# Weight rows stored as four pieces, each piece of all 128 rows together in memory, in an eight-core decoder trunk

## The chip, the cores and the metric

The kernel runs on 8 NeuronCores of one Trainium2 chip. All cores run the same program on their own copies of the inputs; no data passes between them. The metric is device time in microseconds of the slowest core. A profile shows one execution: its span is the time from a core's first instruction to its last, and the measured time is longer than that by what lies around the program.

## What is computed

One layer of a decoder trunk at 256 tokens and width 4096, all in float32. The parts that decide the work are the products with large weights; the attention between them is small.

```
h = rms_norm(x, norm_g)
proj = h @ w_in                      # 4096 x 19504
pool_u, pool_z, q, nsa_z, kc, vc, ks, vs, kw, vw, nsa_g, merge_g = split(proj)
pool_out = pool_mixer(pool_u, pool_w, pool_scale) * silu(pool_z)
...                                  # compressed, selected and sliding-window attention -> o
nsa_out = o * silu(nsa_z)
gm = sigmoid(merge_g + merge_bias)
y = gm[:, :, 0] * (pool_out @ w_pool_up) + gm[:, :, 1] * (nsa_out @ w_nsa_up)
return x + (y @ w_out)               # w_out is 4096 x 4096
```

## The kernel before

A core owns 64 tokens (a quarter of the sequence; `GROUPS` = 4) and one half of the output columns (`HALVES` = 2). Every core reads nearly all weights: only `w_out` is cut in two. So the weights stream through each core once, in one order written out by hand (`CHUNKS`), and everything else hangs on that stream.

A chunk is a tile of weights of 128 rows (the contraction index, one row for each SBUF partition) by 1024 columns. Some carry 512 more columns for keys and values, or 48 for the gates. Two neighbouring chunks make one transfer: 360 transfers `m`, of 2656, 2560 or 2048 float32 words a row. `weights` is one flat array in which the transfers follow each other; inside a transfer, row p of 128 is one run of `PAIRED[m]` words, right behind row p-1. `w_out` is held the same way, as 32 blocks of 128 rows of 2048 words. A transfer's rows are thus contiguous on both sides, in memory and in the SBUF partition.

SyncE issues all of the loads, in the order of m, at line 442. It waits on the semaphore `weights_free` for the place of an earlier transfer: the landing area `raw` is a ring whose places are laid out ahead of time (`PAIR_AT`, `PAIR_FREE`). In the last stage it gets a second area, `raw_late`, where the activations lay before, and more transfers can then be under way. The ring's pairs are reused only after TensorE has multiplied both chunks.

Each landed chunk goes through three engines. ScalarE copies it to a rounded float32r tile `w_hi` (`split_hi`, line 497, after a wait for the landing). VectorE takes the difference `w_lo` = raw - `w_hi`, in place of the raw words (`split_lo`, line 707). TensorE multiplies the activations with `w_hi` and `w_lo` (line 1078; line 1092 for the key and value columns, lines 1059 and 1065 for the pooling branch) and counts `weights_free` up. The compress chunks skip the split (line 1029). Between the chunks, at fixed places of the order, the engines do the normalisation, the attention and the copies out of PSUM.

The two lines that set a transfer's shape are `pair_of` (the place in SBUF: 128 partitions by `PAIRED[m]` words) and `source` (the place in memory). The host code at the end of `kernel` builds `weights` and `w_outs`.

Of the kernel before, what the change touches and what calls it, by code (L numbers as in the profile page):

```python
# [25 lines left out]
P = 128  # L26
# [2 lines left out]
NH = WIDTH // BANK  # L29
KVB = 512  # L30
PAIR = WIDTH + KVB
LANDED = 16
CORES, GROUPS, HALVES = 8, 4, 2
D, T, HD = 4096, 256, 128
KT = D // P
# [65 lines left out]
def stream():  # L101

    def block(kind, b, n):
        return [Chunk(kind, b, kt, None, None, WIDTH, kt == 0, kt == n - 1) for kt in range(n)]

    def beside(first, second, lead=4):

        mixed = first[:lead]
        for a, b in zip(first[lead:], second):
            mixed += [a, b]  # L110
        return mixed + second[len(first) - lead:]

    chunks = []
    for b in range(B_PZ + 1):
        chunks += block("own", b, KT)
    chunks += [Chunk("compress", None, i, None, None, WIDTH, False, False) for i in range(8)]
    for b in [B_PZ + 1] + MERGES[:5]:
        chunks += block("own", b, KT)
    for i in range(2):
        chunks += beside(block("pool_in", B_US[i], KT), block("own", MERGES[5 + i], KT))  # L120
    chunks += block("own", MERGES[7], KT)
    for i in range(2):
        chunks += block("pool", B_PW + i, 4)
    for i in range(4):
        chunks += block("pool_up", B_PUP + i, UT)
    for i in range(4):
        chunks += block("nsa_up", B_NUP + i, UT)
    for i in range(2):
        chunks += block("out", B_OUT + i, KT)


    own = 0
    for c, k in enumerate(chunks):
        if k.kind == "own":
            tile = own // 2
            if own % 2 and tile < KV_BLOCKS * KT:
                k = k._replace(kv=tile // KT, kv_kt=tile % KT, width=PAIR)
            if k.block == B_GATES:
                k = k._replace(width=k.width + GATES)
            chunks[c] = k  # L140
            own += 1
    return chunks


CHUNKS = stream()
# [8 lines left out]
PAIRED = [CHUNKS[c].width + CHUNKS[c + 1].width for c in range(0, N, 2)]  # L154
OUT_AT = START[B_OUT] // 2
assert N % 2 == 0 and START[B_OUT] % 2 == 0
OFFSET = np.cumsum([0] + [P * w for w in PAIRED[:OUT_AT]]).tolist()
# [4 lines left out]
def ring(widths, size):  # L162


    return ring_of(widths, lambda c: [(0, size)])


def ring_of(widths, spans):

    places, free, at, turn = [], [], 0, 0  # L170
    for c, w in enumerate(widths):
        while True:
            lo, hi = spans(c)[turn % len(spans(c))]
            at = max(at, lo) if at <= hi else lo
            if at + w <= hi:
                break
            turn += 1
            at = spans(c)[turn % len(spans(c))][0]
        under = [b for b in range(c) if places[b] < at + w and at < places[b] + widths[b]]
        places.append(at)  # L180
        free.append(max([b + 1 for b in under], default=0))
        at += w

    return places, np.maximum.accumulate(free).tolist()
# [18 lines left out]
PAIR_AT, PAIR_FREE = ring_of(PAIRED, spans)  # L203
PAIR_FREE = [max(free, ACT_FREE_FROM) if m >= ACT_FREE_FROM + 6 else free for m, free in enumerate(PAIR_FREE)]
RAW_AT = [PAIR_AT[c // 2] + (CHUNKS[c - 1].width if c % 2 else 0) for c in range(N)]
HI_AT, HI_FREE = ring([k.width if k.kind != "compress" else 0 for k in CHUNKS], HI_COLS)
assert all(m - free < LANDED for m, free in enumerate(PAIR_FREE))

# [24 lines left out]
def trunk(nc, x_t, x_res, weights, w_out, table, small, out):  # L233
# [7 lines left out]
    def view(name, start, shape, dt=F32):  # L241
        return nc.alloc_sbuf_tensor_at(name, shape, dt, offset=start)

    def sized(name, shape, dt=F32):
        return view(name, region(4 * int(np.prod(shape[1:]))), shape, dt)
# [4 lines left out]
    raw_late = view("raw_late", late_at, [P, ACT_COLS - KEPT_COLS])  # L250
    lo_late = view("lo_late", late_at, [P, ACT_COLS - KEPT_COLS], F32R)
    ring_at = act_at + 4 * RING_FROM
    raw = view("raw", ring_at, [P, RAW_COLS - RING_FROM])
# [45 lines left out]
    s = sized("s", [P, 2, T])  # L299
# [41 lines left out]
    x_landed = [sem(f"x_landed{i}") for i in range(X_PIECES)]  # L341
    raw_landed = [sem(f"raw_landed{i}") for i in range(LANDED)]
    res_landed, out_stored = sem("res_landed"), sem("out_stored")
# [33 lines left out]
    def within(main, late, first, width):  # L377
        if first < ACT_COLS:
            return late[:, first - KEPT_COLS:first - KEPT_COLS + width]
        return main[:, first - RING_FROM:first - RING_FROM + width]  # L380
# [21 lines left out]
    def landed(c):  # L402
        return raw_landed[c // 2 % LANDED], 16 * (c // 2 // LANDED + 1)

    def pair_of(m):
        return within(raw, raw_late, PAIR_AT[m], PAIRED[m])

    def source(m):
        if m < OUT_AT:
            return weights[OFFSET[m]:OFFSET[m + 1]].rearrange("(p w) -> p w", p=P)  # L410
        return w_out[m - OUT_AT]

    def tile_range(b, first):

# [15 lines left out]
    with nc.Block() as block:  # L430

        @block.sync
        def _(sp):
            def load_x(i):
                sp.dma_start(x[:, i * XK:(i + 1) * XK, :], x_t[i]).then_inc(x_landed[i], 16)

            load_x(0)
            sp.dma_start(vec[:], small).then_inc(vec_landed, 16)
            for m in range(N // 2):
                if PAIR_FREE[m]:  # L440
                    sp.wait_ge(weights_free, 2 * PAIR_FREE[m])
                sp.dma_start(pair_of(m), source(m)).then_inc(landed(2 * m)[0], 16)
                if m + 1 < X_PIECES:
                    load_x(m + 1)
                if m == X_PIECES:
                    sp.dma_start(tab[:, 0:C_BAND], table[:, 0:C_BAND]).then_inc(tab_landed, 16)
                    sp.dma_start(tab[0:NEAR, C_BAND:C_END], table[0:NEAR, C_BAND:C_END]).then_inc(band_landed, 16)
                if m == (END[B_LAST_IN] + 16) // 2:

                    sp.wait_ge(weights_free, END[B_LAST_IN] + 1)  # L450
                    sp.dma_start(res[:], x_res).then_inc(res_landed, 16)
            sp.wait_ge(turn_read, B_OUT + 1)
            sp.dma_start(out[:, 0], out_t[:, 0]).then_inc(out_stored, 16)
            for n in range(NH):
                sp.wait_ge(turn_read, LAST_BLOCK + n + 1)
                sp.dma_start(out[:, 1, out_half(n)], out_t[:, 1, out_half(n)]).then_inc(out_stored, 16)
            sp.wait_ge(out_stored, 16 * (1 + NH))
# [556 lines left out]
        def _(pe):  # L1014
# [4 lines left out]
            def multiply(c):  # L1019
# [65 lines left out]
                if k.kv is not None:  # L1085
# [4 lines left out]
                    for t in range(TT):  # L1090
                        for i, (half, w) in enumerate(((0, hi), (1, hi), (0, lo))):
                            m = mm(ps[:, KVBANK + t, :], act[:, k.kv_kt, t * P:(t + 1) * P, half],  # L1092
                                   w[:, WIDTH:PAIR], start=(k.kv_kt == 0 and i == 0),
                                   stop=(k.kv_kt == KT - 1 and i == 2))
# [263 lines left out]
```

## Time and profile before

| | |
|---|---|
| time, median of 3 runs | 1317.18 us (1317.18 to 1319.33) |
| span of the profiled execution, slowest core | 1307.0 us |
| spans of the 8 cores | 1299.9 to 1307.0 us |
| moved by DMA on that core | 435.29 MB, mean 333 GB/s |
| PE, DVE, ACT busy | 89%, 80%, 68% of the span |

The time runs from 1317.18 us to 1319.33 us; the profiled execution's span is some 10 us below the median, and these 10 us lie outside the program. A busy engine is one that executes; the DMA share is the time that packets took on the core's 16 DMA engines, as a share of 16 spans. A packet that waits for memory counts as taking that time, so a DMA share near 100% says that the engines always had a packet, and not that they ran at their own full speed.

### The profile page before, as it was taken

What the parts mean: (1) busy time and instruction counts of PE and PEld (TensorE: products, weight loads), DVE (VectorE), ACT (ScalarE), POOL (GpSimd) and SP (SyncE); (2) the same over time, 40 slices, a digit from 0 to 9 for tenths busy, and PEclk for the clock granted to TensorE, in tenths of its full rate; (3) what the DMA queues carried; (4) which work ended last, traced back from release to release, by engine and by line L of the source; (5) the groups of instructions that cost most, each with busy time, mean ns of one, the idle gap of its engine ahead of it and who ended that gap; (6) DMA issues with size and microseconds to landing.
All of it is one profiled execution on the core that took longest, in us unless ns stands there. A gap on an engine that the chain in (4) does not pass through costs nothing.

```text
span 1307.0 us, 13216 instructions; the slowest of 8 cores (1299.9 to 1307.0 us)
## 1 busy us (share of the span) xinstructions
PE 1157.0 (89%) x5000; PEld 857.1 (66%) x5000; DVE 1040.3 (80%) x927; ACT 892.5 (68%) x913; POOL 14.0 (1%) x14
## 2 busy tenths in 40 slices
PE   4899999989999999999999999998796887887887
PEld 3677776767886777777777766665564655554554
DVE  5768887778588887888888877798798887888877
ACT  5867667667466776767676766677777667676665
POOL 0000000000000000000000000000000000000000
PEclk9999999999999999999999999999999999999989
DMA  9999999999999999999999989999999999999996
GB/s 292 337 311 304 341 348 342 338 344 341 338 331 344 348 336 340 345 340 336 347 340 336 332 311 326 333 345 334 348 318 343 337 341 346 333 348 345 334 344 224
DMA packets 54015, 435.29 MB, mean 333 GB/s; under 512 B 6000, under 2 KB 6464, under 8 KB 7872
## 3 DMA queue, kind: packets, MB, share of 16 engines
q1 hardware_dynamic: 53952, 434.46, 97.7%
q8 instruction: 39, 0.64, 0.2%
q14 instruction: 24, 0.20, 0.1%
HBM read 433.91 MB, written 0.52 MB: 332 GB/s over the span
## 4 chain that ended last, share of the span: by engine, by line
DMA 43%; PE 37%; DVE 9%; ACT 7%; issue 3%; SPq 0%; ACTq 0%; DVEq 0%
DMA raw<-weights 30%; PE ps L1078 19%; PE ps L1092 10%; DVE w_lo L707 7%; DMA raw_late<-weights 6%; ACT w_hi L497 6%; DMA raw<-w_out 4%; PE ps L1065 3%; PE ps L1122 2%; DMA raw_late<-w_out 2%; PE ps L1029 1%; PE ps L1101 1%; DVE lo_late L707 0%; PE ps L1248 0%; DVE s L905 0%
## 5 line engine op out<-in xcount | busy, mean ns | idle before, releaser
L707 DVE TENSOR_TENSOR w_lo<-raw,w_hi 128x1024 fp32r<-128x1024 f32 (+1 forms) x628 | 858.5, 1389 | 216.2 <-ACT w_hi L497 209.9
L497 ACT ACTIVATE w_hi<-raw 128x1024 fp32r<-128x1024 f32 (+1 forms) x628 | 720.6, 1188 | 324.9 <-DMA raw<-weights 282.7
L1078 PE MATMUL ps<-w_hi,act 128*128 128x512 f32 x896 | 304.6, 421 | 72.5 <-DVE w_lo L707 71.5
L1078 PE MATMUL ps<-w_lo,act 128*128 128x512 f32 x896 | 281.9, 396 | 0.0
L1078 PEld LDWEIGHTS ps<-w_hi,act 128*128 128x128 f32 x896 | 154.4, 190 | 156.5 <-DVE w_lo L707 114.3
L1092 PE MATMUL ps<-w_hi,act 128*128 128x512 f32 x768 | 243.6, 398 | 0.0
L1078 PEld LDWEIGHTS ps<-w_lo,act 128*128 128x128 f32 x896 | 169.6, 189 | 39.7
L1092 PEld LDWEIGHTS ps<-w_hi,act 128*128 128x128 f32 x768 | 149.1, 196 | 29.0
L1092 PE MATMUL ps<-w_lo,act 128*128 128x512 f32 x384 | 152.0, 396 | 0.0
L707 DVE TENSOR_TENSOR lo_late<-raw_late,w_hi 128x1024 fp32r<-128x1024 f32 x83 | 97.7, 1221 | 20.2 <-ACT w_hi L497 19.7
L497 ACT ACTIVATE w_hi<-raw_late 128x1024 fp32r<-128x1024 f32 x83 | 83.5, 1053 | 35.7 <-DMA raw_late<-weights 21.1
L1092 PEld LDWEIGHTS ps<-w_lo,act 128*128 128x128 f32 x384 | 75.1, 196 | 14.4
L1065 PE MATMUL ps<-w_hi,act 128*80 128x512 f32 x256 | 72.2, 403 | 11.0 <-DVE w_lo L707 10.6
L1078 PE MATMUL ps<-w_hi,pooled 128*128 128x512 f32 x128 | 46.0, 441 | 21.8 <-DVE pooled L801 11.1
L1078 PE MATMUL ps<-w_hi,nsa 128*128 128x512 f32 x128 | 45.7, 438 | 20.4 <-DVE w_lo L707 13.3
L1078 PE MATMUL ps<-w_hi,y 128*128 128x512 f32 x126 | 46.7, 453 | 19.1 <-DVE w_lo L707 11.7
L1065 PEld LDWEIGHTS ps<-w_hi,act 128*80 128x80 f32 x256 | 36.2, 152 | 38.4 <-DVE w_lo L707 24.3
L1122 PEld LDWEIGHTS ps<-tab,tok 128*128 128x128 f32 x400 | 50.1, 197 | 2.2
L1122 PE MATMUL ps<-tab,tok 128*128 128x64 f32 x400 | 49.0, 277 | 0.0
L1078 PEld LDWEIGHTS ps<-w_hi,y 128*128 128x128 f32 x126 | 20.6, 197 | 40.4 <-DVE w_lo L707 23.2
L1078 PEld LDWEIGHTS ps<-w_hi,pooled 128*128 128x128 f32 x128 | 21.9, 196 | 38.3 <-DVE w_lo L707 22.7
L1078 PEld LDWEIGHTS ps<-w_hi,nsa 128*128 128x128 f32 x128 | 19.9, 188 | 41.3 <-DVE w_lo L707 24.8
(168 smaller groups left out, 656.0 us busy)
## 6 DMA issues: line engine op xcount, KB each, us to landing
raw<-weights SPq DMA_DIRECT2D x176, 1280.0 KB, 15.3
raw<-weights SPq DMA_DIRECT2D x108, 1024.0 KB, 13.3
raw_late<-weights SPq DMA_DIRECT2D x28, 1024.0 KB, 28.2
raw<-weights SPq DMA_DIRECT2D x16, 1328.0 KB, 16.7
raw<-w_out SPq DMA_DIRECT2D x18, 1024.0 KB, 28.8
raw_late<-w_out SPq DMA_DIRECT2D x14, 1024.0 KB, 29.4
x<-x_t SPq DMA_DIRECT2D x8, 512.0 KB, 20.1
res<-x_res SPq DMA_DIRECT2D x1, 512.0 KB, 14.5
```

What stands on the lines that cost most here:

```text
L497: a.activation(w_hi[:, hi_place(c)], raw_of(c), ACT.Copy).then_inc(hi_done, 1)
L707: v.tensor_tensor(lo_of(c), raw_of(c), up(w_hi[:, hi_place(c)]), ALU.subtract).then_inc(split_done, 1)
L1029: m = mm(ps[:, SIDE, n * P:n * P + (KVH + 1) * NC], rows[:, (j - j0) * P:(j - j0 + 1) * P], kb[:, n, j % CMP_STRIDE, :, late:late + NC], s ...
L1065: m = mm(ps[0:NEAR, bank + n, :], act[:, k.kt, 0:NEAR, half], w[:, n * BANK:(n + 1) * BANK], start=(k.first and i == 0), stop=(k.last and ...
L1078: m = mm(ps[:, bank + n, :], st, w[:, n * BANK:(n + 1) * BANK], start=(k.first and part == 0), stop=(k.last and part == 1))
L1092: m = mm(ps[:, KVBANK + t, :], act[:, k.kv_kt, t * P:(t + 1) * P, half], w[:, WIDTH:PAIR], start=(k.kv_kt == 0 and i == 0), stop=(k.kv_kt ...
L1101: m = mm(ps[:, SIDE, :], ones[:], x_sq[:, i % 2, n * BANK:(n + 1) * BANK], start=(i == 0 and n == 0), stop=(i == X_PIECES - 1 and n == XK ...
L1122: m = mm(turned[:, i, :], tok[:, i * P:(i + 1) * P], fold[:, 0:OWN], start=True, stop=True)
```

## The change

Each row of a transfer is cut into `PIECES` = 4 equal runs (664, 640 or 512 words). In memory, run s of all 128 rows now lies together: run 0 of rows 0 to 127, then run 1 of rows 0 to 127, and so on. A row's four runs are therefore 128 runs apart. The host code lays out `weights` and `w_out` so, and the load reads them back with a three-level pattern (row, run, word), so that SBUF holds what it held before. The order, number, sizes in bytes and semaphores of the transfers stay, and so does every instruction of the compute engines.

```
+PIECES = 4
...
     def pair_of(m):
-        return within(raw, raw_late, PAIR_AT[m], PAIRED[m])
+        return within(raw, raw_late, PAIR_AT[m], PAIRED[m]).rearrange("p (s w) -> p s w", s=PIECES)
 
     def source(m):
         if m < OUT_AT:
-            return weights[OFFSET[m]:OFFSET[m + 1]].rearrange("(p w) -> p w", p=P)
-        return w_out[m - OUT_AT]
+            return weights[OFFSET[m]:OFFSET[m + 1]].rearrange("(s p w) -> p s w", p=P, s=PIECES)
+        return w_out[m - OUT_AT].rearrange("s p w -> p s w")
...
-    weights = np.concatenate([np.concatenate([chunk(CHUNKS[2 * m]), chunk(CHUNKS[2 * m + 1])], axis=1).ravel()
-                              for m in range(OUT_AT)])
+    def in_pieces(w):
+        return w.reshape(P, PIECES, -1).transpose(1, 0, 2)
+
+    weights = np.concatenate([in_pieces(np.concatenate([chunk(CHUNKS[2 * m]), chunk(CHUNKS[2 * m + 1])],
+                                                       axis=1)).ravel() for m in range(OUT_AT)])
...
+    w_outs = [np.ascontiguousarray(w.reshape(KT, P, PIECES, -1).transpose(0, 2, 1, 3)) for w in w_outs]
```

## Rows read from the trace of the kernel before

**Rows 1.** The page: its first line, bytes and packets, queues, traffic with memory.
```profile
span 1307.0 us, 13216 instructions; the slowest of 8 cores (1299.9 to 1307.0 us)
DMA packets 54015, 435.29 MB, mean 333 GB/s; under 512 B 6000, under 2 KB 6464, under 8 KB 7872
q1 hardware_dynamic: 53952, 434.46, 97.7%
HBM read 433.91 MB, written 0.52 MB: 332 GB/s over the span
```

**Rows 2.** Stages: length, busy (instructions) of PE, PEld, DVE, ACT, POOL; PEclk, DMA share, GB/s.
```profile
200.00:300.00 100.00, 91.78 (x390) 70.07 (x391) 78.77 (x57) 66.58 (x58) 0.00 (x0) 1.00 1.00 341
400.00:500.00 100.00, 93.25 (x408) 72.84 (x407) 83.20 (x77) 71.55 (x69) 1.92 (x1) 1.00 1.00 342
1100.00:1200.00 100.00, 78.98 (x324) 51.63 (x323) 83.45 (x79) 69.38 (x74) 0.00 (x0) 1.00 1.00 342
1200.00:1307.00 107.00, 84.77 (x316) 55.33 (x316) 82.81 (x76) 67.52 (x70) 0.00 (x0) 0.95 0.89 305
```

**Rows 3.** The chain that ended last, by engine, share of the span.
```profile
DMA 43%; PE 37%; DVE 9%; ACT 7%; issue 3%; SPq 0%; ACTq 0%; DVEq 0%
```

**Rows 4.** Waits: who waited for whom, us in total, times, longest us.
```profile
SPq L442 <- PE ps L1092: 720.3, 191, 11.5
SPq L442 <- PE ps L1078: 380.3, 140, 11.4
ACT w_hi L497 <- DMA raw<-weights: 282.7, 233, 3.2
```

**Rows 5.** DMA issues of the page: count, KB each, median us to landing.
```profile
raw<-weights SPq DMA_DIRECT2D x176, 1280.0 KB, 15.3
raw<-weights SPq DMA_DIRECT2D x108, 1024.0 KB, 13.3
raw_late<-weights SPq DMA_DIRECT2D x28, 1024.0 KB, 28.2
raw<-weights SPq DMA_DIRECT2D x16, 1328.0 KB, 16.7
raw<-w_out SPq DMA_DIRECT2D x18, 1024.0 KB, 28.8
raw_late<-w_out SPq DMA_DIRECT2D x14, 1024.0 KB, 29.4
```

**Rows 6.** DMA of the stretch 100 to 330 us: rows of 10 KiB only.
```profile
DMA packets 8523, 77.64 MB, mean 338 GB/s; under 512 B 945, under 2 KB 945, under 8 KB 945
q1 hardware_dynamic: 8511, 77.48, 98.9%
```

**Rows 7.** DMA of the stretch 1100 to 1200 us: rows of 8 KiB only.
```profile
DMA packets 4694, 34.20 MB, mean 342 GB/s; under 512 B 523, under 2 KB 523, under 8 KB 523
q1 hardware_dynamic: 4689, 34.13, 99.6%
```

**Rows 8.** DMA of the last 5 us: the two stores of 128 rows of 1 KiB.
```profile
DMA packets 288, 0.26 MB, mean 52 GB/s; under 512 B 32, under 2 KB 288, under 8 KB 288
q1 hardware_dynamic: 288, 0.26, 15.2%
```

**Rows 9.** DMA of 860 to 960 us: GB/s in 40 slices of 2.5 us.
```profile
GB/s 338 354 354 351 344 334 341 357 344 338 347 354 324 357 341 344 364 334 298 292 321 321 347 347 331 354 357 341 324 338 354 374 321 347 403 206 292 315 298 331
```

**Rows 10.** DMA of 20 to 45 us: rows of 4 KiB among rows of 10.4 KiB.
```profile
DMA packets 1279, 8.38 MB, mean 335 GB/s; under 512 B 142, under 2 KB 142, under 8 KB 709
q1 hardware_dynamic: 1278, 8.37, 99.3%
```

**Rows 11.** DMA of 58 to 80 us: rows of 10.4 KiB alone.
```profile
DMA packets 776, 7.27 MB, mean 331 GB/s; under 512 B 92, under 2 KB 92, under 8 KB 92
q1 hardware_dynamic: 775, 7.26, 99.7%
```

## The prediction

> **What bounds the kernel now.** I read the page's totals first, then the stages, then the chain and the waits, and last the DMA view of short stretches. The totals: 434.46 MB went through SyncE's queue, and its packets filled 97.7% of the time of 16 DMA engines [rows 1]. The stages say the same without the ends: in three stages of 100 us, early, in the middle and late, the DMA share is 1.00 and the rate 341 or 342 GB/s, while no compute engine is full; PE is busy for 92 to 93 us in the first two but for 79 late, DVE for 79 to 83, ACT for 67 to 72 [rows 2]. The rate does not move when the compute does (PE falls by 14 us of 100, the rate stays), so the stream sets the pace. The chain gives DMA 43% and PE 37% [rows 3], which looks like a shared bound, but SyncE's waits explain that: it waits for PE before most transfers, 720.3 and 380.3 us in total [rows 4], to reuse a place in the ring. That wait costs nothing as long as enough transfers are queued behind the engines. A transfer of 1280 KB takes 15.3 us from issue to landing and one of 1024 KB late 28 to 29 us [rows 5], against 1,310,720 B / 341 GB/s = 3.8 us and 3.1 us of moving: four to nine transfers are under way at any time. And ScalarE, the first user, waits for landings for 282.7 us, 1.2 us at a time [rows 4]. So the time is, to first order, bytes divided by the rate of the 16 DMA engines: 1307.0 us x 97.7% = 1277 us of it, plus about 30 us of start, tail and small gaps. The median of the runs, 1317.18 us, is 10.2 us above the span; I add changes of the span to it.
>
> **What the engines' time is made of.** From 100 to 330 us only rows of 10 KiB move: 8511 packets less 945 small ones (semaphore writes, taken as free) are 7566 rows, in 16 x 230 us x 98.9% = 3640 us [rows 6]: 481 ns a row. From 1100 to 1200 us the rows are of 8 KiB: 4689 - 523 = 4166 rows in 1594 us [rows 7]: 382 ns a row. That is 48.1 and 47.8 ns for a KiB. A straight line through both has a slope of 49.4 ns a KiB and a fixed part of -13 ns a packet, so nothing that can be told from zero: in the loaded stream a packet costs by its bytes. What an engine can do when it isn't held up shows in two other places. At the end, the two stores move 256 packets of 1 KiB in 16 x 5 us x 15.2% = 12.2 us [rows 8]: 47.5 ns each. And the best slice of 2.5 us in the stream shows 403 GB/s [rows 9], or 40.7 ns a KiB on each of 16 engines (rough, since a packet counts whole in one slice and the next slice is low). The difference, 47.5 - 40.7 = 6.8 ns, is my estimate of an engine's fixed time for a packet (from a store, and with the semaphore packets in it, so rather high). And a row of 10 KiB at 40.7 ns a KiB would take 407 ns where it takes 481: some 75 ns, 15%, is time in which the engine holds a packet and waits for memory.
>
> **The change, part by part.** The compute engines, the number and order of transfers, their bytes and their semaphores stay. Three things change in each of the 360 transfers [rows 5].
>
> (a) *More packets.* 360 x 128 = 46,080 rows become 184,320 runs of 2, 2.5 or 2.6 KiB, so 138,240 more packets. On the engines alone: 138,240 x 6.8 ns / 16 = 59 us. That is the upper end if the waiting stays as it is. The lower end is zero: the loaded rows show no fixed part [rows 6, 7], and 6.8 ns x 3 = 20 ns a row is a quarter of the 75 ns in which the engine waits anyway; if the memory behind the engines sets the rate, an engine that asks a little later waits a little less. The mixed stretch at the start points the same way: from 20 to 45 us nearly half of the rows have 4 KiB (709 - 142 = 567 of 1136), and the rate is 335 GB/s against 331 with long rows alone [rows 10, 11]. I do not take zero, because a memory with no slack at all would hold every packet up alike and give one steady rate, and the slices swing from 206 to 403 GB/s around 340 [rows 9]: engines are held up in bursts and run free between them, and in the free time the extra packets cost in full. I take 40%: 24 us.
>
> The Trainium skill's page "DMA: Bandwidth & Descriptors" (section "Why small descriptors are slow (HBM only)") gives a packet a fixed overhead of about 3 cycles in the engine; at the 850 MHz of the same page I estimate 3.5 ns from it, and by that (a) would be 138,240 x 3.5 / 16 = 31 us at most, not 59. It speaks against this change in the same direction, and the store rows lie above its figure.
>
> (b) *Another order of addresses.* An engine no longer reads 8 or 10 KiB in one run, but four runs that lie 256, 320 or 332 KiB apart, and the same run of the neighbouring row then follows 2 to 2.6 KiB behind its own. No row of before shows such reads. Bounds: if it removed the waiting altogether, rows would go at 407 + 20 ns instead of 481, -11% or -143 us; if each run met as much waiting as a whole row does now, 3 x 75 ns more a row, +47%, which no row comes near: slow slices of the stream show 292 to 298 GB/s for 5 us at a time, and a whole run at 295 would be +16%, 200 us. Between those I take no change, the value of the nearest rows: 10 KiB and 8 KiB rows, and a mixture with 4 KiB rows, all run at 331 to 342 GB/s [rows 6, 7, 10, 11], so where a row starts and how long it is has not mattered so far. The runs of 664 words (16 transfers of 1328 KB only) start at odd places, 2656 B apart; at a few per cent of 16 x 3.9 us that is 2 us, taken as part of (a).
>
> (c) *Issuing.* SyncE issues a pattern of 512 runs in place of 128. If that takes longer, it is hidden by the four to nine transfers that are queued [rows 5]; only above 3.1 us a transfer would it count. Behind these issues on SyncE stand the load of the residual and the three stores, which wait for far later events. Cost: none.
>
> Sum: 1317.2 + 24 = 1341 us.
>
> **Rivals.** *1, no change:* the memory sets the rate and takes up the whole of (a). For it: the fixed part of zero in the loaded rows, and 341 to 342 GB/s in every full stage. Against: the swinging slices. Time: 1317 us.
>
> *2, faster:* the waiting shrinks. The mechanism is at the memory side: 16 engines (and those of other cores) each walk along one long run, and two that meet at the same part of the memory stay together for the length of the run; runs of a quarter of the length part them sooner, and the 16 engines now read within one quarter of the transfer if they keep step. For it: engines do wait, 75 ns in 481, and three slices in a row run at 351 to 354 GB/s [rows 9], so the memory can give more than the mean. Against: rows a fifth shorter are not faster for each byte. Compute leaves room: the busiest engine of each stage is at 83 to 93% [rows 2]. At 352 GB/s in place of 338 to 342 the stream's 1277 us shrink by 3.4%, 43 us: 1274 us. It beats (a) as soon as the waiting falls by more than 24 us of 1277, about 9 ns a row of 10 KiB.
>
> *3, much slower:* the four runs of a row meet in the same part of the memory because they lie a power of two apart. That holds for the transfers of 1024 KB alone (168 of 360, runs 256 KiB apart), and would bring their rate to the lowest that the stream shows for several us, 295 GB/s: 168 x (1,048,576 / 295 - 1,048,576 / 342 ns) = 168 x 0.49 us = 82 us, with (a) 1423 us. It decides once these transfers take over 0.15 us longer for their addresses alone. Against: today's pitch of 8 KiB is a power of two also and runs at 342 [rows 7]. The Trainium skill's page "DMA: Bandwidth & Descriptors" (section "Latency and other measured facts") has copies that slow down at row pitches of 512 KiB and more; no run here shows such pitches yet.
>
> *4, it does not do what it says:* the transfers are cut up no finer in the engine than before (runs put together in a packet), and nothing changes but (b). This would count as case 1 or 2.
>
> **Chances.** Forecast (slower by 0.2 to 5%): 0.42. Rival 1, within 0.2%, about what a measurement of this kernel can tell from no change: 0.18. Rival 2, with part of 4: 0.32. Rival 3, or another loss beyond 5%: 0.08. So faster 0.32, same 0.18, slower 0.50. The range: the upper end of (a), all 59 us, gives 1376; I go a little beyond, to 1385, into rival 3. Below, rival 2's 1274 with some margin gives 1268. Outside lie about 0.08 above and 0.09 below. The forecast's own range is 1320 to 1376.
>
> **What would show it.** In the DMA view some 192,000 packets, nearly all between 2 and 8 KB or just at 2 KB. Step (a): in stretches with a DMA share near 1.00, four runs together take 9 to 20 ns more than the 481 or 382 ns of a row, and the rate falls from 338 and 342 to some 332 GB/s; compute engines wait longer for landings, and each stage stretches alike. If (a) is hidden, rate and stages stay. If rival 2 holds, the rate is above 345 GB/s at a share near 1.00, and where PE is at 93% it becomes the limit. Rival 3 shows as a slower stretch after 830 us, where all transfers are of 1024 KB, with the stretch from 100 to 330 us unchanged. The prediction is wrong if the waiting inside packets changes by more than some 9 ns a row, in either direction: (b) is the step with least under it.

## The result and the profile after

The changed kernel took 1391.66 us (median of 4 runs, 1388.81 to 1393.13) beside 1318.26 us before: a ratio of 1.0557, 95% interval 1.0518 to 1.0596, 73.4 us slower. The forecast was 1341 us with a range up to 1385; the direction was right and the size was not. In some executions the cores of one half of the chip show a lower clock and take some per cent longer; these are left out of all times and ratios here and below.

The page of the changed kernel, its first line, bytes and packets, and SyncE's queue, as in [rows 1]:

```profile
span 1389.0 us, 13216 instructions; the slowest of 8 cores (1382.2 to 1389.0 us)
DMA packets 192255, 435.29 MB, mean 313 GB/s; under 512 B 6000, under 2 KB 6464, under 8 KB 192192
q1 hardware_dynamic: 192192, 434.46, 97.1%
```

The same bytes move in 192,192 packets in place of 53,952: exactly the 138,240 more that were counted, so nothing was put together again on the way. The queue's packets fill 97.1% of 1389.0 us, that is 1349 us, where they filled 97.7% of 1307.0 us, 1277 us [rows 1]. Of the 82 us by which this span is longer, 72 lie in the packets' own time.

The 82 us are more than the 73.4 us of the medians for a reason that lies in the trace of before. In every execution whose spans are on record the time is about 1.8 us longer than the slowest core's span, 1390.83 us against 1389.0 in the one profiled here. So the 10 us between the span of 1307.0 us and the median of 1317.18 did not lie outside the program: the profiled execution of before took about 1309 us, some 8 us less than the median. The trace of before is thus some 0.6% quicker than the runs that it stands for, and a part of each difference between the two traces is that.

The stages, with the columns of [rows 2]:

```profile
200.00:300.00 100.00, 87.29 (x351) 65.44 (x350) 72.10 (x50) 61.42 (x54) 0.00 (x0) 0.97 0.99 323
400.00:500.00 100.00, 89.54 (x381) 67.75 (x382) 78.84 (x71) 64.54 (x60) 1.92 (x1) 1.00 1.00 323
1100.00:1200.00 100.00, 77.55 (x316) 51.97 (x315) 75.40 (x67) 64.85 (x69) 0.00 (x0) 0.98 0.98 317
```

The rate has fallen from 341 or 342 GB/s to 323 and 317 while the DMA share stays near 1.00. PE has less to do in each stage, 87 to 90 us in place of 92 to 93 in the first two. The stream still sets the pace, at a lower rate, from beginning to end.

The chain, the waits (us in total, times, longest) and two of the DMA issues (count, KB each, us to landing):

```profile
DMA 54%; PE 27%; DVE 8%; ACT 6%; issue 3%; SPq 2%; ACTq 0%; DVEq 0%
```

```profile
ACT w_hi L498 <- DMA raw<-weights: 353.3, 245, 3.9
```

```profile
raw<-weights SPq DMA_DIRECT2D x176, 1280.0 KB, 16.9
raw_late<-weights SPq DMA_DIRECT2D x28, 1024.0 KB, 17.1
```

DMA's share of the chain rose from 43% [rows 3] to 54%, and ScalarE waits for landings for 353.3 us in place of 282.7 [rows 4]. One row moved in a way that looks like a gain: a late transfer now lands 17.1 us after its issue, not 28.2 [rows 5]. At 317 GB/s a transfer takes 3.3 us to move, so that is five under way, not nine.

The packets, from the DMA view of the two stretches of [rows 6, 7], 100 to 330 us and then 1100 to 1200 us:

```profile
DMA packets 29506, 73.37 MB, mean 319 GB/s; under 512 B 894, under 2 KB 894, under 8 KB 29495
q1 hardware_dynamic: 29495, 73.22, 98.7%
...
DMA packets 15923, 31.68 MB, mean 317 GB/s; under 512 B 484, under 2 KB 484, under 8 KB 15918
q1 hardware_dynamic: 15918, 31.61, 97.8%
```

In the first, 29,495 - 894 = 28,601 runs of 2.5 KiB in 16 x 230 us x 98.7% = 3632 us: 127.0 ns each, 508 ns for the four of a row where the whole row took 481. In the second, 15,434 runs of 2 KiB in 1565 us: 101.4 ns, 406 for a row where it took 382. A row costs 27 and 23 ns more for three more packets, 8 to 9 ns each as the two traces stand.

### The profile page after: what moved, and what is told of

The parts are those of the page before. It is cut to its first block, busy times and chain, and to the rows that moved or that the text cites. A ratio compares the mean times of both kernels' runs of the same rounds, so it can differ in the third digit from the quotient of the medians.

```text
span 1389.0 us, 13216 instructions; the slowest of 8 cores (1382.2 to 1389.0 us)
## 1 busy us (share of the span) xinstructions
PE 1181.6 (85%) x5000; PEld 861.7 (62%) x5000; DVE 1042.8 (75%) x927; ACT 890.7 (64%) x913; POOL 12.4 (1%) x14
## 2 busy tenths in 40 slices
DMA packets 192255, 435.29 MB, mean 313 GB/s; under 512 B 6000, under 2 KB 6464, under 8 KB 192192
## 3 DMA queue, kind: packets, MB, share of 16 engines
q1 hardware_dynamic: 192192, 434.46, 97.1%
## 4 chain that ended last, share of the span: by engine, by line
DMA 54%; PE 27%; DVE 8%; ACT 6%; issue 3%; SPq 2%; ACTq 0%; DVEq 0%
DMA raw<-weights 41%; PE ps L1079 13%; PE ps L1093 8%; DVE w_lo L708 6%; ACT w_hi L498 5%; DMA raw_late<-weights 5%; DMA raw<-w_out 4%; DMA raw_late<-w_out 4%; PE ps L1123 2%; PE ps L1066 1%; SPq L436 1%; PE ps L1030 1%; PE ps L1102 1%; DVE lo_late L708 1%; PE ps L1120 0%
## 5 line engine op out<-in xcount | busy, mean ns | idle before, releaser
L498 ACT ACTIVATE w_hi<-raw 128x1024 fp32r<-128x1024 f32 (+1 forms) x628 | 719.3, 1185 | 401.8 <-DMA raw<-weights 353.3
L1079 PE MATMUL ps<-w_hi,act 128*128 128x512 f32 x896 | 310.0, 427 | 104.6 <-DVE w_lo L708 103.6
L1079 PE MATMUL ps<-w_lo,act 128*128 128x512 f32 x896 | 285.0, 399 | 0.0
L1093 PE MATMUL ps<-w_hi,act 128*128 128x512 f32 x768 | 246.1, 402 | 0.0
L1093 PE MATMUL ps<-w_lo,act 128*128 128x512 f32 x384 | 153.3, 399 | 0.0
L1079 PE MATMUL ps<-w_hi,pooled 128*128 128x512 f32 x128 | 45.4, 437 | 25.3 <-DVE pooled L802 10.4
L1079 PEld LDWEIGHTS ps<-w_hi,y 128*128 128x128 f32 x126 | 18.9, 188 | 52.4 <-DVE w_lo L708 28.5
## 6 DMA issues: line engine op xcount, KB each, us to landing
raw_late<-weights SPq DMA_DIRECT2D x28, 1024.0 KB, 17.1
raw<-w_out SPq DMA_DIRECT2D x18, 1024.0 KB, 17.6
```

What stands on the lines that cost most here:

```text
L498: a.activation(w_hi[:, hi_place(c)], raw_of(c), ACT.Copy).then_inc(hi_done, 1)
L1079: m = mm(ps[:, bank + n, :], st, w[:, n * BANK:(n + 1) * BANK], start=(k.first and part == 0), stop=(k.last and part == 1))
```

## The experiments

In all of them the kernel before ran on the same chip as well. Chips differ by a per cent or so (the kernel before took 1311 to 1332 us), so times are compared on one chip, or as ratios to the kernel before. Theory A: the number of packets costs the time. Theory B: the addresses do, since an engine now jumps between runs that lie far apart.

**Four pieces, addresses as before.** The pieces of a row lie behind each other, kept apart by 256 B.

```
-            return weights[OFFSET[m]:OFFSET[m + 1]].rearrange("(s p w) -> p s w", p=P, s=PIECES)
+            return weights[OFFSET[m]:OFFSET[m + 1]].rearrange("(p s w) -> p s w", p=P, s=PIECES)[:, :, 0:PAIRED[m] // PIECES]
...
```

> Four pieces a row as in the change, but a row's four pieces lie behind each other as before, with a gap of 256 B after each, so that they stay separate packets. As many packets as in the change, the order of addresses of before. Theory A, packets: as slow as the change, 1385 to 1397 us. Theory B, addresses: most of the loss goes, 1320 to 1350 us.

Measured: 1381.36 us beside 1310.74, a ratio of 1.0559 (1.0528 to 1.0591). The change had 1.0557. The page shows that the pieces stayed separate packets, as many as in the change:

```profile
DMA packets 192255, 435.29 MB, mean 316 GB/s; under 512 B 6000, under 2 KB 6464, under 8 KB 192192
```

With the old order of addresses and the new number of packets the whole loss is there, and theory B falls for this change.

**Whole rows, other addresses.** The rows of four neighbouring transfers are interleaved in memory.

```
+            first = m // FAR * FAR
+            group = weights[OFFSET[first]:OFFSET[first + FAR]].rearrange("(p j w) -> p j w", p=P, j=FAR)
+            return group[:, m - first, 0:PAIRED[m]]
...
```

> Rows whole as before, but the rows of four neighbouring transfers lie interleaved in memory, so that the next row of a transfer lies 32 to 42 KiB behind the last one. As many packets as before, with other addresses. Theory A, packets: no change, 1314 to 1322 us. Theory B, addresses (where the next run starts matters): slower by 10 us or more.

Measured: 1320.43 us, a ratio of 1.0078 (1.0062 to 1.0093), 9 us slower. So addresses are not free: it missed theory A's "no change" and stayed just below theory B's 10 us. The DMA view of 100 to 330 us, with the whole rows of 10 KiB now 40 KiB apart or more:

```profile
DMA packets 8359, 76.16 MB, mean 331 GB/s; under 512 B 926, under 2 KB 926, under 8 KB 926
```

331 GB/s, where the kernel held to five transfers (below), whose early part is that of before, has 336 on the same chip; the late rows of 8 KiB run at 341 in both. It is an effect of its own, a seventh of the change's, and the kernel with the gaps shows no sign that the change suffers from it.

**Two pieces and eight.** The change with another `PIECES`.

```
-PIECES = 4
+PIECES = 2
```

> Two pieces a row in place of four (runs of 1024, 1280 or 1328 words; 46,080 more packets than before in place of 138,240). Theory A, packets: each added packet costs its DMA engine some 6 ns in full, 46,080 x 6 / 16 = 17 us, and with half as many packets in the queue SyncE's issue no longer blocks for long, so little is added by engines that run dry: 1333 to 1345 us. Theory B, addresses: what costs is that an engine jumps between runs that lie hundreds of KiB apart; one jump a row in place of three leaves a third to a half of the 73 us or more: 1343 to 1360 us.

> The kernel with eight pieces a row (runs of 1024 to 1328 B, 322,560 more packets than whole rows). Engine time alone: 7/3 x 52 = 122 us, a ratio of 1.09 to before. Theory E adds engines without work, more than with four pieces since eight pieces fill the queue with half as many transfers: 50 us or more on top, a ratio of 1.13 to 1.17. If the cost of a packet were taken up by the waiting for memory as more of it comes, a ratio below 1.08.

Measured: two pieces 1331.21 us beside 1310.74, a ratio of 1.0157 (1.0139 to 1.0175), which scaled to the 1317 us of the first chip is 1338 us, and so where theory A had it; eight pieces 1490.97 us beside 1316.3, 1.1320 (1.1288 to 1.1352). Worked out for each added packet on 16 engines: 20.5 us x 16 / 46,080 = 7.1 ns, 8.5 ns for the change, and 174.7 us x 16 / 322,560 = 8.7 ns. The cost follows the count of packets over a factor of seven, a little less for the first ones. Nothing takes it up, and with 1 KiB runs there is no jump. The ratio of eight pieces lies at the lower end of what theory E expected, 1.13 to 1.17, and well above the 1.09 of the engine's own time. Theory E has the engines short of work because the queue is full; it is tried further down.

**No more than five transfers under way.** The trace after shows five late transfers under way in place of nine. Here the kernel before is held to five.

```
+                if m >= ACT_FREE_FROM:
+                    sp.wait_ge(*landed(2 * (m - 5)))
                 sp.dma_start(pair_of(m), source(m)).then_inc(landed(2 * m)[0], 16)
```

> Rows as before; in the late stage, where up to ten transfers are under way, SyncE waits so that no more than five are, which is what the change's trace shows there. Theory A with a queue that runs dry: five in place of ten costs the late stage (some 290 us) 1 to 3%, 3 to 9 us: 1321 to 1327 us. If five whole-row transfers are enough, no change: 1317 to 1320 us, and the engines that run dry in the change do so because of how issuing blocks and not because of the depth.

Measured: 1311.57 us, a ratio of 0.9998 (0.9963 to 1.0034). The late transfers land after some 15 us here, and it costs nothing that can be measured: five transfers under way are enough for whole rows there.

**The stream by itself.** These kernels keep the 360 loads and leave out the rest of the computation: SyncE issues each transfer when the fifth before it has landed.

```
+            for m in range(N // 2):
+                if m >= DEPTH:
+                    sp.wait_ge(landed[m % DEPTH], 16 * (m // DEPTH))
+                sp.dma_start(place(m), source(m)).then_inc(landed[m % DEPTH], 16)
...
```

> Only the stream of weights on all 8 cores: the 360 transfers of before with whole rows, each issued when the fifth before it has landed; no compute engine works (one store of zeros at the end). Theory A (each packet costs its engine in full, beside the waiting for memory): the engines go as in the kernel, 481 ns and 382 ns a row, 1260 to 1290 us. The time is for comparison with the next kernel.

> The same stream with four pieces a row laid out as in the change, compute left out. Theory A, packets: 138,240 x 8.3 ns / 16 = 72 us slower than the stream of whole rows, give or take 12. Theory C, the loss comes from how the compute engines free places late while SyncE's issue blocks: no more than 20 us slower than the stream of whole rows.

> The stream of whole rows on one core alone, the other seven idle; compute left out, one store of 4 MB of zeros at the end. If waiting comes from sharing memory with another core, it goes: some 407 ns for a row of 10 KiB in place of 481, 1020 to 1090 us. If an engine waits as long alone, 1260 us or more.

> The stream in four pieces on one core alone, compute left out, the same store. Theory A, packets: the fixed time of a packet is the engine's own and stays when nobody shares the memory, 45 to 75 us slower than the stream of whole rows alone. Theory D, the cost of a packet lies in the contention at the memory: less than 20 us slower.

Measured on one chip: with eight cores 1286.21 us for whole rows and 1366.52 us in pieces, 80.3 us more; with one core alone 1022.30 and 1074.75 us, 52.4 us more. The pages, first line and packets, of whole rows and of pieces on one core:

```profile
span 1020.5 us, 393 instructions
...
DMA packets 51987, 432.85 MB, mean 424 GB/s; under 512 B 5776, under 2 KB 5776, under 8 KB 5776
```

```profile
span 1072.9 us, 393 instructions
...
DMA packets 190227, 432.85 MB, mean 403 GB/s; under 512 B 5776, under 2 KB 5776, under 8 KB 190096
...
q1 hardware_dynamic: 190224, 432.82, 103.4%
```

Two things follow. The compute hides little of the loss, if any: without it the loss is 80 us, with it 73. And 52.4 us x 16 / 138,240 = 6.1 ns is an engine's own price for a packet, with no other core at the memory. Theory C (places freed late) and theory D (all of it contention) fall. The other 28 us of the 80 come only when other cores stream too. The 103.4% say that packets of one engine overlap a little here, so the price is taken from the times and not from the packets' own durations.

The rates of one core from 100 to 400 us, rows of 10 KiB and then runs of 2.5 KiB, say the same:

```profile
DMA packets 14197, 128.27 MB, mean 428 GB/s; under 512 B 1569, under 2 KB 1569, under 8 KB 1569
...
DMA packets 49666, 122.26 MB, mean 408 GB/s; under 512 B 1504, under 2 KB 1504, under 8 KB 49665
```

A row takes 10,240 B x 16 / 428 GB/s = 383 ns and a run 2560 B x 16 / 408 = 100.4 ns. The line through both has 37.7 ns a KiB and a fixed part of 6.2 ns a packet; whole rows of 8 KiB, at 426 GB/s from 850 to 1000 us, lie on it with 308 ns.

The rule of the Trainium skill that spoke against the change ("DMA: Bandwidth & Descriptors", section "Why small descriptors are slow (HBM only)") has the direction right. By the estimate from its 3 cycles the added packets would cost 31 us; the single core measured 52, and the measurement decides.

**Is it the queue, that holds too few transfers?** Theory E: an engine that runs ahead finds no work, since the queue is full of packets for the others. Ten transfers allowed in place of five, and then two queues in turn.

```
-            for m in range(N // 2):
+            for m in range(0, N // 2, 2):
...
+        @block.scalar
+        def _(se):
+            for m in range(1, N // 2, 2):
+                if m >= DEPTH:
+                    se.wait_ge(landed[m % DEPTH], 16 * (m // DEPTH))
+                se.dma_start(place(m), source(m)).then_inc(landed[m % DEPTH], 16)
```

> Stream of whole rows alone on 8 cores, compute left out, as before but each transfer is issued when the tenth before it has landed, not the fifth. If an engine that runs ahead finds no work with five transfers issued, ten give it some: 5 to 15 us faster than the 1286 us with five. If five are enough, no change.

> Stream in four pieces alone on 8 cores, compute left out, ten transfers allowed. Theory E, the queue holds a limited number of packets, some five transfers of 33 packets an engine: SyncE's issue blocks before ten are under way, so no gain, 1360 to 1370 us, and the DMA view shows the same time to landing as with five. Rival: the depth in transfers counts, 1345 to 1355 us.

> As the last one, but the transfers are issued by SyncE and ScalarE in turn, so that two queues hold packets. Theory E: engines that run ahead find work in the other queue, and the loss beyond the engines' own time for packets (28 of 80 us) goes for the most part: 1335 to 1350 us. Rival, the packets' cost under shared memory is in the packets themselves: no gain, 1360 to 1370 us.

Measured on one chip: whole rows 1275.93 us, pieces 1352.75 us (76.8 more), pieces from two queues 1357.51 us. Rows and pieces are both some 10 us lower than with five transfers, as a gain by depth was expected to look; but those ran on another chip, where the kernel before was slower too. Against the kernel before on their own chips, five and ten transfers are the same to within about a per cent: ratios of 0.9663 and 0.9686 for rows, 1.0266 and 1.0269 for pieces. The DMA issues of the three, as count, KB each, us to landing: whole rows, pieces, and pieces from two queues.

```profile
slot<-weights SPq DMA_DIRECT2D x136, 1024.0 KB, 31.2
```

```profile
slot<-weights SPq DMA_DIRECT2D x136, 1024.0 KB, 17.6
```

```profile
slot<-weights SPq DMA_DIRECT2D x75, 1024.0 KB, 31.3
slot<-weights ACTq DMA_DIRECT2D x61, 1024.0 KB, 30.8
```

Ten transfers of whole rows are under way for 31.2 us; in pieces only some five fit, 17.6 us, though ten are allowed. So one queue holds fewer transfers when their rows are cut, and theory E was right on that. It is no fixed number of packets: in the kernels with two, four and eight pieces a late transfer lands after 22.7, 17.1 and 14.0 us, which at their rates makes some seven, five and four under way, more packets each time. With a second queue ten are under way again, and the time does not fall, it rises by 5 us. The limit is real and costs nothing that shows here: theory E, which expected 1335 to 1350 us from two queues, falls.

**Whose contention is it?** Two neighbouring cores alone (first fence, against the kernel for one core), with the eight-core stream on the same chip, and, the other way round, fewer packets (second fence): two transfers joined into one, rows of 16 to 21 KB.

```
-    r = run_bass_kernel_spmd(nc, in_maps[:1], core_ids=[0])
+    r = run_bass_kernel_spmd(nc, in_maps[:2], core_ids=[0, 1])
...
```

```
-            return weights[OFFSET[m]:OFFSET[m + 1]].rearrange("(p w) -> p w", p=P)
+            return weights[OFFSET[2 * m]:OFFSET[2 * m + 2]].rearrange("(p w) -> p w", p=P)
...
```

> The stream of whole rows alone on 8 cores once more, compute left out, as the measure for the next kernels on the same chip: 1270 to 1290 us.

> The stream of whole rows on two neighbouring cores, the other six idle; compute left out, a store of 2 MB of zeros a core. If all of the waiting comes from the one neighbour at the same memory: as slow as with eight cores, 1265 to 1295 us. If it comes from all cores together: near the 1022 us of one core.

> The stream in four pieces on two neighbouring cores, compute left out. If the part of a packet's cost that one core alone does not show (80 us with eight cores against 52 with one) comes from the one neighbour: 72 to 88 us slower than whole rows on two cores. If it needs all eight: 48 to 58 us slower.

> The stream alone on 8 cores, compute left out, with two transfers joined into one: rows of 16 to 21 KB in one run, 180 transfers, 23,040 fewer packets than whole rows if such a row stays one packet. Theory A (each packet costs its engine 8 to 9 ns when all cores stream): 12 us faster than whole rows, 8 to 16. Rival, only short runs are dear: no change within 4 us. If the engine cuts long rows, the packet count shows it.

Measured: whole rows on eight cores 1287.83 us, on two 1287.22 us; pieces on two 1370.26 us, 83.0 us more. The page of the two cores with whole rows:

```profile
span 1285.2 us, 393 instructions; the slowest of 2 cores (1283.6 to 1285.2 us)
...
DMA packets 51987, 430.75 MB, mean 335 GB/s; under 512 B 5776, under 2 KB 5776, under 8 KB 5776
```

One neighbour takes a core from 424 to 335 GB/s, a fall far larger than the difference between the two chips, and six more change nothing. So both parts of the waiting that were open come from that neighbour: the 264 us between one core and eight, and the 28 us by which it makes the added packets dearer. By the Trainium skill's "HBM Reference" (section "Specifications (TRN2)") two cores share one memory, with about 425 GB/s for a core alone and 358 for each of two; the 424 agree, the 335 lie lower.

The joined rows took 1280.80 us (two runs, 1278.87 and 1282.73), 7.0 us less than whole rows: between the 8 to 16 us that theory A expected and the 4 us of its rival. They did stay whole; the page, packets:

```profile
DMA packets 26065, 429.15 MB, mean 336 GB/s; under 512 B 2896, under 2 KB 2896, under 8 KB 3024
```

For 23,040 packets of data fewer that is 4.9 ns each, with the two runs 3.9 us apart. Five joined transfers are also twice as many bytes under way, and the two are not separated, so that fewer packets gain something is likely and not shown. This was tried in the stream alone, not in the kernel, whose ring is laid out for today's transfers. No run here beats the kernel before with all of its computation.

## Why the prediction was wrong, step by step

- **What bounds the kernel:** right. The stream sets the pace: the loss without compute (77 to 83 us) is about the loss with it (73), and the stages shown slow down by 5 to 7%. That the median lies 10.2 us above the span was a difference between executions; the changes of the span that were added to it are not touched by that.
- **What the engines' time is made of:** the waiting was taken as 75 ns of a 10 KiB row. Alone, a core moves such a row in 383 ns against 481 when sharing: 98 ns of waiting. The estimate was too small, since the slice of 403 GB/s was not free of waiting.
- **(a), more packets: this is the step that failed.** The bounds were 0 and 59 us and the choice 40% of the upper, 24 us, because "an engine that asks a little later waits a little less"; the term measured 73 us. The engine does not wait less. 73.4 us x 16 / 46,080 is 25 ns for each row, where 40% of the estimate was 8: 6.1 x 3 = 18 ns are the engine's own price in full, as one core alone shows it, and the other 7 ns come on top of it with the neighbour. The two rows that spoke for zero, 10 KiB and 8 KiB rows with a fixed part of -13 ns in the line through them, cannot show it: 8.5 ns is 0.85 ns a KiB in the one and 1.06 in the other, a difference of 0.2 in 48, less than two stretches of one trace differ (338 GB/s from 100 to 330 us [rows 6] and 341 from 200 to 300 us [rows 2] are 0.4 ns a KiB). Drawn out to 2 KiB, such a line says little.
- **The 6.8 ns for a packet** came near the 6.1 of one core alone, but by luck. Its subtraction used 40.7 ns a KiB from that slice; with the 37.7 of one core the same stores, 47.5 ns, give 9.8 ns, and these hold the semaphore packets too. Two errors went against each other. Taken in full, 59 us would still have been the better forecast.
- **The upper bound of (a)** was too low as well. The price was that of an unhindered engine, and a neighbour at the same memory raises it to 8.5 ns in the changed kernel and 8.9 to 9.6 ns in the streams. That put the result 6.7 us above the range.
- **(b), addresses:** no change was taken, and the kernel with gaps bears it out for this change. The reason given, that where a row starts has not mattered, was too broad: interleaved rows cost 0.8%.
- **(c), issuing:** no cost, as said, though not quite as reasoned. The queue holds some five transfers of these packets, which the prediction did not foresee; the held-back kernel and the two queues show no cost of it.
- **The rivals:** no change and faster both fall with the rate of 317 to 323 GB/s. The power of two falls too: the rows of 10 KiB, whose pieces lie 320 KiB apart, slowed like those of 8 KiB, and the pieces without any large stride are as slow. That runs are put together again falls with the count of packets.

Left open is how the neighbour makes a packet dearer. That it needs the neighbour is shown, and that neither the queue nor the compute makes it; what happens at the memory no view here shows. Nor does any run separate the reading of a packet from memory and its writing into SBUF, so on which side the engine's own 6 ns arise is open too.

## What to carry to other kernels

Where the DMA engines are the bound, count packets: each one costs an engine's time in full, here 6 ns alone and 7 to 10 ns beside a busy neighbour, even though the engine seems to wait for memory for a fifth of its time. Here the waiting inside packets was no slack that other work could use, so price an added packet at its full cost unless a row of about the same size shows otherwise. A stream kernel that only loads, on one core and on two, separates the engine's own price from the neighbour's in two pairs of runs.

## What the runs showed that was not expected

One core alone streams at 424 GB/s; with a single neighbour it falls to 335, as with all eight cores working. A queue of SyncE's held ten transfers of whole rows, all that were allowed, but only about five when each row was four packets, and no cost of that showed. The interleaved rows, with as many packets, were 0.8% slower. Alone, an engine's packets overlap: their times add up to 103.4% of the span when rows are cut.
